# Reordered steps of an eight-core hybrid decoder block: first loads and products, third gate's bias, memory tokens, merges

### What is the reference?

```python
h = rmsnorm(x, g_mix)                       # x (1, 1024, 1024) f32
proj = h @ w_in                             # 1024 x 5896
qa, ka, va, qf, kf, vf, fl, qm, gl = split(proj)
ya = swa_attention(rmsnorm(qa), rmsnorm(ka), va, sink, rel_bias) @ w_o_swa   # window 128, 8 heads, 2 key heads
log_f = log_sigmoid(fl + b_forget)
yf = forgetting_attention(rmsnorm(qf), rmsnorm(kf), vf, log_f) @ w_o_fox     # causal over 1024 keys, 8 heads
mk, mv = split(rmsnorm(mem, g_mem) @ w_mem_kv)                               # 256 memory tokens
ym = memory_attention(rmsnorm(qm), rmsnorm(mk), mv) @ w_o_mem                # 4 heads of 128
gates = sigmoid(gl + b_gate)                # three gates of 1024 columns
x = x + (gates[0] * ya + gates[1] * yf + gates[2] * ym) @ w_out
x = x + square(relu(rmsnorm(x, g_mlp) @ w_mlp_up)) @ w_mlp_down              # 1024 -> 4096 -> 1024
```

### What was edited?

It does four things. (1) For blocks 0 and 1 the products with the high weights (`highs`) are issued apart from those with the low weights (`lows`): they wait for ScalarE's part of the split alone, and for pieces 0 to 4 both blocks' highs go ahead of both blocks' lows. (2) The token rows of block 1 are loaded after the features of block 2, and the row statistics, the relative-bias steps and the outputs of blocks 0 and 1 change places. (3) In `AFTER`, from the first gate to the MLP, the splits are placed anew: the third gate's bias step (`gate_out` 2) stands ahead of the sigmoids' neighbours and right behind the gate's last piece on VectorE, the memory tokens' splits (`mem`) come up to three pieces earlier, the turns of `qm` and of the forgetting outputs come later, and each merge stands directly behind its projection. (4) A merge waits for its own gate's sigmoid by the order of the list, since the sigmoid of gate 0 is now ahead of gate 1's.

```diff
-    ("gate", 0, 0): [("raw", J_QM), SPLIT],
+    ("gate", 0, 0): [SPLIT, ("raw", J_QM)],
+    ("gate", 0, 1): [SPLIT],
+    ("gate", 0, 2): [SPLIT, SPLIT],
+    ("gate", 0, 3): [],
+    ("gate", 0, 4): [SPLIT, SPLIT],
+    ("gate", 0, 5): [SPLIT],
     ("gate", 0, 6): [],
-    ("gate", 0, 7): [("gate_out", 0), SPLIT],
-    ("gate", 1, 0): [SPLIT, SPLIT, ("load_prev",)],
-    ("gate", 1, 3): [SPLIT, ("ssq", J_QA)],
-    ("gate", 1, 4): [SPLIT],
-    ("gate", 1, 5): [SPLIT, ("dup", J_QA)],
-    ("gate", 1, 6): [("load_mem",)],
-    ("gate", 1, 7): [("gate_out", 1), SPLIT, ("load_bias",)],
+    ("gate", 0, 7): [("gate_out", 0)],
+    ("gate", 1, 0): [SPLIT, ("load_prev",)],
+    ("gate", 1, 1): [SPLIT, SPLIT],
+    ("gate", 1, 2): [SPLIT],
+    ("gate", 1, 3): [SPLIT, ("ssq", J_QA), SPLIT],
+    ("gate", 1, 4): [("dup", J_QA)],
+    ("gate", 1, 5): [SPLIT, ("load_mem",)],
+    ("gate", 1, 6): [("load_bias",), ("gate_out", 1)],
+    ("gate", 1, 7): [SPLIT, SPLIT],
     ("gate", 2, 0): [SPLIT, SPLIT],
-    ("gate", 2, 1): [SPLIT, ("turn", "job", J_QA), ("values", 7), ("ssq", J_QM)],
-    ("gate", 2, 2): [SPLIT, ("x_prev",)],
-    ("gate", 2, 3): [("gather", 7), ("out", 7), ("dup", J_QM), SPLIT],
-    ("gate", 2, 4): [SPLIT, ("mem", 0)],
-    ("gate", 2, 5): [SPLIT, ("mem", 1)],
-    ("gate", 2, 6): [("turn", "job", J_QM), ("turn", "oT", 1), ("sigmoid", 1), ("sigmoid", 0)],
-    ("gate", 2, 7): [("gate_out", 2), SPLIT, SPLIT],
-    ("swakv", 0): [SPLIT, ("room", "fox_k7")],
-    ("swakv", 1): [("raw", J_KA), ("ssq", J_KA), SPLIT, ("swav",)],
-    ("memk", 0): [SPLIT, ("sigmoid", 2), ("room", "gate_bias"), ("room", "raw_q")],
-    ("memk", 1): [("dup", J_KA), SPLIT],
-    ("memk", 2): [("turn", "job", J_KA), SPLIT, ("bias_mask",)],
-    ("memk", 3): [SPLIT, ("raw", J_KM), ("raw", J_KM + 1), ("scores", 8), ("ssq", J_KM), ("ssq", J_KM + 1)],
-    ("memv", 0): [SPLIT, ("exp", 8)],
-    ("memv", 1): [("dup", J_KM), ("dup", J_KM + 1), ("turn", "probs", 8), ("scores", 9), SPLIT],
-    ("memv", 2): [("exp", 9), ("values", 8), ("turn", "job", J_KM), ("turn", "job", J_KM + 1), ("out", 8), SPLIT],
-    ("memv", 3): [("turn", "probs", 9), ("memv",), ("scores", 10), SPLIT, ("room", "raw_late"), ("room", "q_hi"), ("room", "q_lo"), ("room", "mem_hi"), ("room", "mem_lo")],
...
-    ("wo", 1, 1, 0): [SPLIT, ("merge", 1, 0)],
-    ("wo", 1, 1, 1): [("turn", "oT", 0), ("values", 10), SPLIT],
-    ("wo", 0, 0, 0): [("out", 10), SPLIT, ("merge", 1, 1), ("room", "swa_kv"), ("room", "dup"), ("room", "probs"), ("room", "pt0"), ("room", "pt1"), ("room", "vm")],
-    ("wo", 0, 0, 1): [SPLIT, ("turn", "oT", 2), ("merge", 0, 0)],
-    ("wo", 0, 1, 0): [SPLIT],
-    ("wo", 0, 1, 1): [("merge", 0, 1)],
...
+    ("gate", 0, 0): [SPLIT, ("raw", J_QM)],
+    ("gate", 0, 1): [SPLIT],
+    ("gate", 0, 2): [SPLIT, SPLIT],
+    ("gate", 0, 3): [],
+    ("gate", 0, 4): [SPLIT, SPLIT],
+    ("gate", 0, 5): [SPLIT],
     ("gate", 0, 6): [],
-    ("gate", 0, 7): [("gate_out", 0), SPLIT],
-    ("gate", 1, 0): [SPLIT, SPLIT, ("load_prev",)],
-    ("gate", 1, 3): [SPLIT, ("ssq", J_QA)],
-    ("gate", 1, 4): [SPLIT],
-    ("gate", 1, 5): [SPLIT, ("dup", J_QA)],
-    ("gate", 1, 6): [("load_mem",)],
-    ("gate", 1, 7): [("gate_out", 1), SPLIT, ("load_bias",)],
+    ("gate", 0, 7): [("gate_out", 0)],
+    ("gate", 1, 0): [SPLIT, ("load_prev",)],
+    ("gate", 1, 1): [SPLIT, SPLIT],
+    ("gate", 1, 2): [SPLIT],
+    ("gate", 1, 3): [SPLIT, ("ssq", J_QA), SPLIT],
+    ("gate", 1, 4): [("dup", J_QA)],
+    ("gate", 1, 5): [SPLIT, ("load_mem",)],
+    ("gate", 1, 6): [("load_bias",), ("gate_out", 1)],
+    ("gate", 1, 7): [SPLIT, SPLIT],
     ("gate", 2, 0): [SPLIT, SPLIT],
-    ("gate", 2, 1): [SPLIT, ("turn", "job", J_QA), ("values", 7), ("ssq", J_QM)],
-    ("gate", 2, 2): [SPLIT, ("x_prev",)],
-    ("gate", 2, 3): [("gather", 7), ("out", 7), ("dup", J_QM), SPLIT],
-    ("gate", 2, 4): [SPLIT, ("mem", 0)],
-    ("gate", 2, 5): [SPLIT, ("mem", 1)],
-    ("gate", 2, 6): [("turn", "job", J_QM), ("turn", "oT", 1), ("sigmoid", 1), ("sigmoid", 0)],
-    ("gate", 2, 7): [("gate_out", 2), SPLIT, SPLIT],
-    ("swakv", 0): [SPLIT, ("room", "fox_k7")],
-    ("swakv", 1): [("raw", J_KA), ("ssq", J_KA), SPLIT, ("swav",)],
-    ("memk", 0): [SPLIT, ("sigmoid", 2), ("room", "gate_bias"), ("room", "raw_q")],
-    ("memk", 1): [("dup", J_KA), SPLIT],
-    ("memk", 2): [("turn", "job", J_KA), SPLIT, ("bias_mask",)],
-    ("memk", 3): [SPLIT, ("raw", J_KM), ("raw", J_KM + 1), ("scores", 8), ("ssq", J_KM), ("ssq", J_KM + 1)],
-    ("memv", 0): [SPLIT, ("exp", 8)],
-    ("memv", 1): [("dup", J_KM), ("dup", J_KM + 1), ("turn", "probs", 8), ("scores", 9), SPLIT],
-    ("memv", 2): [("exp", 9), ("values", 8), ("turn", "job", J_KM), ("turn", "job", J_KM + 1), ("out", 8), SPLIT],
-    ("memv", 3): [("turn", "probs", 9), ("memv",), ("scores", 10), SPLIT, ("room", "raw_late"), ("room", "q_hi"), ("room", "q_lo"), ("room", "mem_hi"), ("room", "mem_lo")],
-    ("wo", 1, 0, 0): [("values", 9), SPLIT, ("exp", 10)],
-    ("wo", 1, 0, 1): [("out", 9), SPLIT, ("turn", "probs", 10)],
-    ("wo", 1, 1, 0): [SPLIT, ("merge", 1, 0)],
-    ("wo", 1, 1, 1): [("turn", "oT", 0), ("values", 10), SPLIT],
-    ("wo", 0, 0, 0): [("out", 10), SPLIT, ("merge", 1, 1), ("room", "swa_kv"), ("room", "dup"), ("room", "probs"), ("room", "pt0"), ("room", "pt1"), ("room", "vm")],
-    ("wo", 0, 0, 1): [SPLIT, ("turn", "oT", 2), ("merge", 0, 0)],
-    ("wo", 0, 1, 0): [SPLIT],
-    ("wo", 0, 1, 1): [("merge", 0, 1)],
-    ("wo", 2, 0, 0): [("room", "o_tok"), ("room", "oT_fox"), ("room", "gate0")],
-    ("wo", 2, 0, 1): [("merge", 2, 0), SPLIT],
-    ("wo", 2, 1, 0): [("turn", "merged", 0), SPLIT],
+    ("gate", 2, 1): [("turn", "job", J_QA), ("ssq", J_QM), ("values", 7), SPLIT],
+    ("gate", 2, 2): [("x_prev",), ("dup", J_QM), ("out", 7), SPLIT, ("mem", 0)],
+    ("gate", 2, 3): [("mem", 1)],
+    ("gate", 2, 4): [("gather", 7), SPLIT],
+    ("gate", 2, 5): [SPLIT],
+    ("gate", 2, 6): [("room", "raw_q"), ("sigmoid", 0), ("sigmoid", 1), ("gate_out", 2), SPLIT],
+    ("gate", 2, 7): [],
+    ("swakv", 0): [("turn", "job", J_QM)],
+    ("swakv", 1): [SPLIT, ("raw", J_KA), SPLIT, ("swav",), ("turn", "oT", 1), ("room", "fox_k7")],
+    ("memk", 0): [("ssq", J_KA), SPLIT],
+    ("memk", 1): [("dup", J_KA), SPLIT, SPLIT, ("sigmoid", 2)],
+    ("memk", 2): [("turn", "job", J_KA), SPLIT, ("raw", J_KM), ("bias_mask",)],
+    ("memk", 3): [("scores", 8), ("raw", J_KM + 1), ("ssq", J_KM), ("ssq", J_KM + 1)],
+    ("memv", 0): [],
+    ("memv", 1): [("room", "q_hi"), SPLIT, ("dup", J_KM), ("dup", J_KM + 1), ("exp", 8), ("turn", "probs", 8), ("room", "gate_bias"), ("room", "raw_late"), ("scores", 9), SPLIT],
+    ("memv", 2): [("values", 8), SPLIT, ("exp", 9), ("turn", "job", J_KM), ("turn", "job", J_KM + 1), ("out", 8), ("room", "mem_hi")],
+    ("memv", 3): [SPLIT, ("turn", "probs", 9), ("memv",), ("scores", 10), SPLIT, ("room", "q_lo"), ("values", 9), ("room", "mem_lo")],
+    ("wo", 1, 0, 0): [SPLIT, ("merge", 1, 0)],
+    ("wo", 1, 0, 1): [("room", "probs"), ("exp", 10), ("out", 9)],
+    ("wo", 1, 1, 0): [SPLIT, ("turn", "probs", 10), SPLIT],
+    ("wo", 1, 1, 1): [("merge", 1, 1), ("turn", "oT", 0), ("values", 10), SPLIT, ("room", "vm")],
+    ("wo", 0, 0, 0): [("out", 10), ("room", "dup"), SPLIT, ("merge", 0, 0), ("room", "pt1")],
+    ("wo", 0, 0, 1): [("room", "pt0"), SPLIT, ("room", "swa_kv"), ("turn", "oT", 2), ("merge", 0, 1)],
+    ("wo", 0, 1, 0): [("room", "merged")],
+    ("wo", 0, 1, 1): [SPLIT],
+    ("wo", 2, 0, 0): [SPLIT],
+    ("wo", 2, 0, 1): [],
+    ("wo", 2, 1, 0): [("merge", 2, 0), ("room", "gate2"), ("room", "o_tok"), SPLIT, ("turn", "merged", 0), ("room", "oT_fox")],
     ("wo", 2, 1, 1): [("merge", 2, 1), SPLIT],
-    ("wout", 0, 0): [SPLIT, ("room", "oT0"), ("room", "oT1"), ("room", "gate2")],
-    ("wout", 0, 1): [SPLIT, ("turn", "merged", 1)],
-    ("wout", 1, 0): [SPLIT],
-    ("wout", 1, 1): [SPLIT],
-    ("wout", 0, 2): [SPLIT, ("room", "merged")],
-    ("wout", 0, 3): [("residual", 0), SPLIT],
-    ("wout", 1, 2): [("turn", "hm", 0), SPLIT],
-    ("wout", 1, 3): [("residual", 1), SPLIT],
-    ("up", 0, 1): [("turn", "hm", 1), SPLIT],
-    ("up", 0, 2): [SPLIT, SPLIT, ("mlp_square",)],
-    ("up", 0, 3): [SPLIT, SPLIT, ("mlp_stat",)],
+    ("wout", 0, 0): [("turn", "merged", 1), ("room", "oT1"), SPLIT, SPLIT, ("room", "gate0")],
...
@@ -231,8 +239,8 @@
     tl = [("warm",), ("x", 0, 0), ("split", 0), ("x", 1, 0), ("split", 1), ("x", 0, 1), ("x", 1, 1), ("split", 2)]
     for k in range(5):
         tl += [("kv", 0, k), ("kv", 1, k)] + ([] if k not in (0, 2) else [("x", 0, 2 + k // 2), ("x", 1, 2 + k // 2)]) + [("split", k + 3)]
-    tl += [("rows", 0), ("rows", 1), ("bias_prep",), ("x", 2), ("rows", 2), ("kv", 0, 5), ("kv", 0, 6), ("kv", 0, 7), ("kvout", 0), ("ssq", 0)]
-    tl += [("kv", 1, 5), ("bias",), ("kv", 1, 6), ("kv", 1, 7), ("dup", 0), ("kvout", 1)]
```

(68 more changed lines are left out.)

### What did one profiled run look like?

How to read it: one execution, slowest core, us unless ns; L and a number is a source line. 1 busy time by engine, 2 the same in 40 slices (tenths; PEclk the granted TensorE clock), 3 DMA queues, 4 the chain that set the end, 5 groups by cost and what they waited for, 6 DMA issues and landing times.

```text
span 372.6 us, 5271 instructions; the slowest of 8 cores (367.9 to 372.6 us)
## 1 busy us (share of the span) xinstructions
PE 356.2 (96%) x1896; PEld 301.4 (81%) x1896; DVE 292.0 (78%) x406; ACT 251.3 (67%) x373; POOL 50.3 (13%) x63
## 2 busy tenths in 40 slices
PE   5799999999999999999997999999999999999996
PEld 5798999999975468888887878887677888888884
DVE  0565554454587998799897897999999999999891
ACT  2648545465437478597788985863949979887870
POOL 1003141693062300001020102000001000000000
PEclk9999999999999999999999899999999999999999
DMA  6992342576999999898999985599999999999911
GB/s 143 279 294 85 116 157 74 153 214 164 260 271 293 296 293 250 237 297 225 239 251 290 311 276 154 141 321 305 270 325 362 271 358 321 285 365 310 359 74 56
DMA packets 32998, 90.78 MB, mean 244 GB/s; under 512 B 3587, under 2 KB 6828, under 8 KB 32716
## 3 DMA queue, kind: packets, MB, share of 16 engines
q1 hardware_dynamic: 30716, 85.26, 75.2%
q10 hardware_dynamic: 2256, 5.18, 5.3%
HBM read 87.80 MB, written 2.11 MB: 241 GB/s over the span
## 4 chain that ended last, share of the span: by engine, by line
PE 62%; DVE 13%; DMA 8%; ACT 6%; issue 6%; SPq 3%; POOL 1%; ACTq 0%; DVEq 0%; POOLq 0%
PE psum L654 17%; PE psum L655 17%; PE psum L656 17%; PE psum L888 5%; DMA w_landed<-in_w_in 4%; DVE w_lo L1352 3%; ACT w_hi L1137 3%; DMA row_slot<-in_x_rows 2%; PE psum L719 2%; DMA row_slot<-in_mem_rows 2%; PE psum L750 2%; SPq L939 2%; SPq L944 1%; DVE dup L1445 1%; PE psum L679 1%
## 5 line engine op out<-in xcount | busy, mean ns | idle before, releaser
L1352 DVE SCALAR_TENSOR_TENSOR w_lo<-w_landed,vecs,w_hi 128x1024 fp32r<-128x1024 f32 (+4 forms) x89 | 94.3, 1100 | 14.5 <-ACT w_hi L1137 14.3
L1137 ACT ACTIVATE w_hi<-w_landed,vecs 128x1024 fp32r<-128x1024 f32 (+4 forms) x89 | 84.5, 1002 | 10.9 <-DMA w_landed<-in_w_in 6.5
L1351 DVE TENSOR_TENSOR w_lo<-w_landed,w_hi 128x1024 fp32r<-128x1024 f32 x52 | 61.5, 1217 | 1.5 <-ACT w_hi L1137 1.1
L1137 ACT ACTIVATE w_hi<-w_landed 128x1024 fp32r<-128x1024 f32 x52 | 53.2, 1060 | 6.7 <-PE psum L656 4.2
L654 PE MATMUL psum<-w_hi,xt_slot_hi 128*128 128x384 f32 x168 | 54.5, 324 | 0.1
L655 PE MATMUL psum<-w_lo,xt_slot_hi 128*128 128x384 f32 x168 | 53.7, 320 | 0.0
L656 PE MATMUL psum<-w_hi,xt_slot_lo 128*128 128x384 f32 x168 | 53.6, 319 | 0.0
L1112 POOL TENSOR_TENSOR head_rstd<-head_ssq,minus_half 128x8 f32<-128x8 f32 (+1 forms) x12 | 19.4, 1619 | 128.4 <-DVE head_ssq L1433 128.4
L654 PE MATMUL psum<-w_hi,xt_own_hi 128*128 128x512 f32 (+3 forms) x80 | 30.7, 384 | 4.7 <-DVE w_lo L1352 4.7
L654 PEld LDWEIGHTS psum<-w_hi,xt_slot_hi 128*128 128x128 f32 x168 | 31.6, 188 | 0.7 <-issue 0.3
L655 PEld LDWEIGHTS psum<-w_lo,xt_slot_hi 128*128 128x128 f32 x168 | 31.6, 188 | 0.0
(11 more groups left out here) (246 smaller groups left out, 730.7 us busy)
## 6 DMA issues: line engine op xcount, KB each, us to landing
w_landed<-in_w_in SPq DMA_DIRECT2D x38, 512.0 KB, 6.9
w_landed<-in_w_mlp_up SPq DMA_DIRECT2D x32, 512.0 KB, 20.1
w_landed<-in_w_mlp_down SPq DMA_DIRECT2D x32, 512.0 KB, 19.8
w_landed<-in_w_mem_kv SPq DMA_DIRECT2D x8, 512.0 KB, 14.4
w_landed<-in_w_out SPq DMA_DIRECT2D x8, 512.0 KB, 11.0
w_landed<-in_w_in SPq DMA_DIRECT2D x7, 516.0 KB, 10.4
row_slot<-in_x_rows SPq DMA_DIRECT2D x7, 512.0 KB, 7.6
xt_slot_landed<-in_x_feat SPq DMA_DIRECT2D x6, 512.0 KB, 5.0
```

Source lines behind the costliest of these rows:

```text
L1137: copy = lambda out, src, **scale: nc.scalar.activation(out, src, ACT.Copy, **scale)
L1351: return tt(out, psum_part, hi.bitcast(F32), ALU.subtract)
L1352: return ve.scalar_tensor_tensor(out=out, in0=psum_part, scalar=scale, in1=hi.bitcast(F32), op0=ALU.mult, op1=ALU.subtract)
```

### How long did it take before?

| | before |
|---|---|
| median of 3 runs | 375.03 us (373.99 to 376.9) |
| the profiled execution's own time | 374.36 us |
| its span on the slowest core, core 5 | 372.6 us |
| spans of cores 0 to 7 | 368.5, 371.6, 367.9, 369.6, 369.1, 372.6, 368.2, 371.6 us |
| granted TensorE clock, cores 0 to 7 | 0.998, 0.995, 1.000, 0.995, 1.000, 0.995, 0.999, 0.991 |
| busy: TensorE, VectorE, ScalarE | 356.2 (96%), 292.0 (78%), 251.3 us (67%) |
| DMA | 90.78 MB, mean 244 GB/s |

### What was expected?

The prediction took TensorE to bound the kernel, busy for 356.2 of 372.6 us, so only gaps and slow stretches could be won: 1.0 + 2.0 + 1.0 = 4.0 us, from 375.03 to 371.0 us, range 368.0 to 374.8.

### What happened to the run time?

The kernel now needs 0.67% less time.

The change takes the median from 374.65 us (8 runs, 372.57 to 376.9) to 371.58 us (8 runs, 370.77 to 373.61): 3.07 us less, ratio 0.9933, 95% interval 0.9907 to 0.9959. That is faster beyond its uncertainty and within 1%. The ratio is not the quotient of the two medians: by the ratio the gain is 2.5 us, by its interval 1.5 to 3.5 us. In some executions the cores of one die are granted less clock (0.81 to 0.92 on the slowest ones) and the time is some per cent longer; the medians here are over all executions, the ratios and the mean spans over the others alone. The forecast was 371.0 us, range 368.0 to 374.8.

What follows compares the result with a forecast made beforehand.

Steps and rivals of the forecast that it cites:

- terms of 1.0, 2.0 and 1.0 us: Forecast gains at the start, at the memory keys, and at later waits before the MLP; sum 4.0 us.
- Start: Block 0's last kv piece: high-weight products begin at about 29.4 instead of 30.75 us; gain 1.0 us on every core.
- Memory keys: Third gate's bias done during the window keys: 1.94 us gap and clock dip should go; 2.0 us counted.
- The clock: After the memory-key gap, about eight matmuls start 0.43 us apart instead of 0.23; this 1.6 us dip should go.
- From memory keys to the MLP: Waits for probabilities, together 2.7 us before the MLP; earlier probabilities steps and merges may remove a third, 1.0 us.
- other side: Late or bunched splits leave VectorE behind TensorE: 1 us waits in four places, new clock dip, 379 us; slower: 0.08.
- the MLP takes the lead over: MLP at full DMA load: transfers end some 12 us before the end, so an earlier start should survive.

### Why the forecast came out right in its total and partly wrong in its steps

**The outcome and its main cause.** The kernel became 3.07 us faster (371.58 against 374.65 us, ratio 0.9933), where 371.0 us was forecast. A little over half comes from the start: with only the split products, loads and outputs of the first blocks changed, the mean of the cores' spans fell by 1.44 us (368.68 against 370.12 us). With only the later steps changed it fell by 1.07 us; the difference of the two has a standard error of 0.19 us. They add up to the 2.49 us that the whole change took off the mean of the spans. At the start TensorE now takes up each landed piece before VectorE has formed its low part, and block 0's outputs leave PSUM in time for block 2; the first without the second won nothing, and the second without the first was not run. Counted from the moment at which ScalarE starts to split the eighth piece, the first query product comes after 79.6 us instead of 80.9. Once won there, the lead stays to the last matmul, since TensorE is busy for 96% of the span. That the total came so near the forecast is partly luck: against terms of 1.0, 2.0 and 1.0 us stand about 1.4 us at the start, 0.8 at the memory keys and 0.15 behind them (0.3 us won just before the MLP, 0.15 lost on the way there), besides 0.2 us in the gates that no term named. The forecast also held a gain of over 1% a little likelier (0.50) than one within 1% (0.42), which it became.

**Start: size about right, mechanism incomplete.** The forecast gave 1.0 us to issuing the high-weight products apart, because they need not wait for VectorE's 1.3 us. With these products apart and nothing else, the time did not move (ratio 1.0002, interval 0.9982 to 1.0022). Counted from the eighth piece's split, TensorE was 0.85 us ahead at the relative-bias product, and then waited 0.6 to 1.5 us on every core for block 0's outputs to leave the PSUM banks that block 2 writes: ScalarE did two blocks' row statistics first. Block 2's first product came as late as before (9.3 against 9.2 us behind that split). The change also puts these outputs ahead of the row statistics, and with both it came after 7.5 us. The step that failed is the one that took an earlier start of TensorE as won without asking which engine stands ready behind it. The trace before already had the sign: ScalarE's copy of block 0 began at 32.6 us on core 2, behind two row statistics, and TensorE waited 0.5 us for `logits`.

The Trainium skill's page "PSUM — Partial Sum Buffer", section "Engine vs sequencer instructions", says that the queues of ScalarE and VectorE are strictly first in, first out. The traces here agree: in the kernel with only the products apart, the copy of block 0 began at 33.16 us, at the end of block 2's row statistic (32.10 to 33.25 with its read-out), although block 0's last product had ended by 28.9.

**Memory keys: the gap went, the gain did not all stay.** The forecast took 2.0 us from the wait for the third gate's bias and the fall of the clock behind it, a value between 3.5 us for a core with the fall and 1.2 us for one without. The gap did go: from window to memory keys TensorE needs 6.09 us on the mean core instead of 6.88. But with this one move alone the kernel before took 374.92 us (ratio 1.0004, interval 0.9983 to 1.0025): 1.0 us less at the memory keys, 1.2 us more from there to `w_out`, with a new wait of 0.9 to 1.4 us for the window keys' `dup` on every core. On the cores without a further delay (four in each kernel) VectorE had the window keys ready 14.8 us behind the first window product with the move as without it, so TensorE, now ahead, only waited there instead. The bias move is part of a new order of some fifty entries, and the whole order gives about 1.1 us, where the forecast had 2.0 for this place and 1.0 for what follows.

**The clock: moved, not cured.** The forecast counted the fall of the granted clock as tied to the gap and so as gone with it. It is tied to gaps, and the change made a new one. Behind a wait of 1.0 us for the transposed probabilities at step 9, three of eight cores fell to starts 0.43 us apart (0.23 otherwise), which costs each 1.7 us. With this step behind the first projection piece again, that wait and these falls were gone (one of 0.8 us came 8 us later, without a fall), and the ratio was 0.9909. The mean of the spans was 0.97 us lower than with the whole change (366.66 against 367.63 us, standard error of the difference 0.26), 0.64 us of it clock; but 0.85 us of difference lay ahead of the query products in the profiled executions, where the two kernels are the same, and from memory keys to `w_out` it was 0.5 us (57.28 against 57.79). So about 0.5 us was lost to the new gap and its falls.

**From memory keys to the MLP: 1.0 us forecast, 0.15 found.** From memory keys to `w_out` the kernel needs 57.79 us instead of 57.64; just before the MLP it wins 0.3 us. Two waits for probabilities (0.8 and 0.9 us) went, and one for the transposed probabilities (1.0 us), a longer one at the merge (0.7 instead of 0.2 us) and the falls of the clock came. The forecast's other side named such new waits, 1 us in four places with a fall of the clock, and 379 us for them; four waits alone give 379.0 and the fall of 1.6 us makes it 380.6. They came in part, the ones named here and one ahead of the first forgetting scores, where old waits had gone.

**Kept: the MLP takes the lead over.** From the first MLP product to the last matmul it is 94.06 us before and 94.02 after, as forecast from the slack of the transfers.

**Not foreseen, and no loss that the times show.** TensorE waits 1.0 to 2.1 us ahead of the first forgetting scores, because ScalarE now splits a piece before it copies the memory queries. With this order put back the gain against the kernel before was the same (ratio 0.9918, interval 0.9894 to 0.9942): the old wait of 0.8 us for the first probabilities came back in its place. By the mean spans the two gains were 2.41 and 2.49 us, with a standard error of 0.3 us on their difference, so a small loss would not be seen.

### What carries over to other kernels?

When a bottleneck engine is let start earlier, look up what it meets next: whose outputs must leave the buffers that it writes, and where these outputs stand in their engine's queue. In a stretch in which two in-order engines are both nearly full, moving one step ahead moves the wait, and only the sum from one fixed point to the next (here the starts of named matmuls) shows whether anything was won. Compare the mean of all cores' spans as well as the slowest core: effects of 0.3%, at the edge of the slowest core's interval, were plain there. Take both within one session, as the same kernel had mean spans 1.5 us apart in two; and count a stretch of a trace from an event that the change does not touch, here the split of the last landed piece, since landings alone moved by 0.8 us between executions of the same start.

### What did the runs show of the hardware?

Nearly always the granted clock fell where TensorE had just waited, and only on some cores. Counted in the eight kernels' profiled executions (eight cores each), cores whose granted clock fell below 0.9 over 4 us:

| stretch, us | wait of TensorE in it | falls, cores of kernels with it | without it |
|---|---|---|---|
| 8 to 20 | pieces' low parts (products together) | 7 of 24 | 1 of 40 |
| 132 to 140 | memory queries' copy, 1.0 to 3.3 us | 4 of 24 | 0 of 40 |
| 200 to 208 | third gate's bias, 1.2 to 3.0 us | 2 of 24 | 0 of 32 |
| 228 to 240 | transposed probabilities of step 9, 0.9 to 1.0 us | 8 of 24 | 0 of 40 |

(The kernel with the early bias step alone kept the third row's wait on three cores, had no fall there and is left out of that row.) A fall that lies within one 4 us row of the profile reads 0.57 to 0.59 there, which is 1.6 to 1.7 us. Over the runs that count, 29% of the cores had a mean clock below 0.997 before (28 runs), 52% after, 64% with the steps alone and 17% with the start alone. The slowest core was one of them in 19 of the 28 runs before and in 7 of the 8 after. Before, in the profiled execution, the rows of core 5 (busy times, granted clock, DMA):

```profile
200.00:204.00 4.00, 2.06 (x16) 1.76 (x15) 3.25 (x5) 3.97 (x6) 0.00 (x0) 0.98 0.90 252
204.00:208.00 4.00, 4.00 (x12) 3.21 (x11) 3.32 (x6) 3.97 (x10) 0.00 (x0) 0.59 1.02 349
```

TensorE was busy for 2.06 of 4 us, and then had 0.59 of the clock over the next four, that is most of them at 1.2 instead of 2.4 GHz. The Trainium skill's page "TensorE: Matmul & The Clock Gate", section "What's actually happening", says that the throttled state is the default and that activity releases it. The traces agree: the fall stands behind the gap, and ends while TensorE is busy. At the memory queries' copy the four cores that fell were those with the longest waits (2.1 to 3.3 us; none of the 20 with 1.0 to 1.8 us fell). But at step 9 a wait of 1.0 us was enough on a third of the cores (8 of 24), and at the third gate's bias a wait of 3.0 us brought none, while 1.9 and 2.0 us did, so the length of the wait alone does not decide. That was not expected, and what does decide was not tested.
